# Diagonal scores of a gated linear recurrence: from 32 small matmuls per head to an elementwise product and four column sums

**Profile.** The page is one execution under the profiler, slowest core; times in us unless marked ns, Lnnn a source line. Parts: engine busy times, 40 slices in busy tenths (PEclk is TensorE's granted clock), DMA queues, the critical chain, the costliest instruction groups (busy, mean ns, idle before and its releaser), DMA issues.

```text
span 1198.5 us, 24092 instructions
## 1 busy us (share of the span) xinstructions
PE 1169.3 (98%) x9718; PEld 1129.2 (94%) x9718; DVE 815.0 (68%) x1498; ACT 508.3 (42%) x850; POOL 180.3 (15%) x152
## 2 busy tenths in 40 slices
PE   8999999999899999999999999999999999999996
PEld 8998889998798999999999999999999999999995
DVE  6995777557887557798627863686458844786547
ACT  5411212436755446665314541355125521554335
POOL 5210000100000244200210021001200030001365
PEclk9999999999899999999999999999999999999998
DMA  8441223527444411411372127222731255122503
GB/s 298 117 123 50 83 84 122 179 61 222 118 124 165 178 36 40 139 37 46 91 256 90 55 64 273 103 60 55 240 133 55 56 180 193 54 56 61 206 25 119
DMA packets 84815, 139.31 MB, mean 116 GB/s; under 512 B 26360, under 2 KB 52504, under 8 KB 84696
## 3 DMA queue, kind: packets, MB, share of 16 engines
q1 hardware_dynamic: 84704, 137.77, 35.8%
HBM read 97.89 MB, written 40.03 MB: 115 GB/s over the span
## 4 chain that ended last, share of the span: by engine, by line
PE 86%; DVE 7%; ACT 2%; issue 2%; DMA 2%; SPq 1%; POOL 0%; POOLq 0%; ACTq 0%; DVEq 0%
PE psum L1984 31%; PE psum L1668 16%; PE psum L1956 15%; PE psum L1687 6%; PE psum L2067 5%; PE psum L1745 3%; PE psum L1657 1%; DVE R L2594 1%; PE psum L1798 1%; PE psum L1780 1%; DMA raw<-in_w_up 1%; PE psum L1793 1%; DMA raw<-in_w_units 1%; PE psum L1865 1%; PE psum L1827 1%
## 5 line engine op out<-in xcount | busy, mean ns | idle before, releaser
L1984 PE MATMUL psum<-XH,wh 128*128 128x258 f32 x640 | 181.4, 283 | 3.0 <-DVE TR L2599 1.5
L1984 PE MATMUL psum<-XH,wl 128*128 128x258 f32 x640 | 181.0, 283 | 0.0
L1984 PE MATMUL psum<-TR,wh 128*128 128x258 f32 x640 | 180.9, 283 | 0.0
L1984 PE MATMUL psum<-XL,wh 128*128 128x258 f32 x640 | 179.8, 282 | 0.0
L1598 POOL TENSOR_TENSOR wl<-raw,wh 128x512 fp32r<-128x512 f32 (+2 forms) x36 | 57.7, 1606 | 567.7 <-ACT wh L1273 557.1
L1984 PEld LDWEIGHTS psum<-XH,wh 128*128 128x128 f32 x640 | 121.0, 189 | 3.7 <-issue 3.7
L1956 PE MATMUL psum<-AH,wl 128*128 128x344 f32 x384 | 123.1, 320 | 0.0
L1956 PE MATMUL psum<-AL,wh 128*128 128x344 f32 x384 | 123.1, 320 | 0.0
L1956 PE MATMUL psum<-AH,wh 128*128 128x344 f32 x384 | 122.8, 320 | 0.0
L1984 PEld LDWEIGHTS psum<-XL,wh 128*128 128x128 f32 x640 | 121.5, 190 | 0.0
L1984 PEld LDWEIGHTS psum<-XH,wl 128*128 128x128 f32 x640 | 120.9, 189 | 0.0
(11 more groups left out here) (413 smaller groups left out, 2807.3 us busy)
## 6 DMA issues: line engine op xcount, KB each, us to landing
raw<-in_w_up SPq DMA_DIRECT2D x44, 512.0 KB, 4.1
ub<-rscr SPq DMA_DIRECT2D x16, 516.0 KB, 5.0
rscr<-ub SPq DMA_DIRECT2D x16, 516.0 KB, 3.2
raw<-in_w_dn SPq DMA_DIRECT2D x32, 256.0 KB, 3.4
raw<-in_w_units SPq DMA_DIRECT2D x15, 512.0 KB, 4.8
fscr<-st SPq DMA_DIRECT2D x10, 516.0 KB, 3.0
R<-in_xT SPq DMA_DIRECT2D x8, 516.0 KB, 6.5
RS<-rscr SPq DMA_DIRECT2D x8, 516.0 KB, 4.4
```

The lines of the kernel that those rows point to most:

```text
L1984: ins = nc.tensor.matmul(psum[:, bank, 0:QW], a[:, k * P:(k + 1) * P], x, start=(start and p_ == 0), stop=(stop and p_ == 2), skip_group_c ...
```

**Starting point.**

- time, median of 3 runs: 1200.25 us (1199.51 to 1201.22)
- span of the profiled execution: 1198.5 us
- PE (TensorE matmul) busy: 1169.3 us, 98%
- DVE (VectorE) busy: 815.0 us, 68%
- ACT (ScalarE) busy: 508.3 us, 42%
- chain that ended last: PE 86%, DVE 7%, ACT 2%, issue 2%, DMA 2%

**Reference program.**

```python
def step(S, inp):                       # one chunk
    qc, lfc, kc, vc = inp
    b = jnp.cumsum(lfc, axis=1)
    diff = b[:, :, None] - b[:, None]
    decay = jnp.where(causal, jnp.exp(jnp.where(causal, diff, 0.0)), 0.0)
    scores = jnp.einsum('bthd,btshd,bshd->btsh', qc, decay, kc)
    o = (jnp.einsum('btsh,bshe->bthe', scores, vc)
         + jnp.einsum('bthd,bhde->bthe', qc * jnp.exp(b), S))
    ...
```

**Patch.** Level 0 is now computed as level 1 is. VectorE multiplies K and Q elementwise, over all 1024 tokens, times 128, into the tile KTQ, behind the product of neighbours; TensorE sums it over the partitions with `ones_rms` (filled with 1/128) in four matmuls of 256 columns, one to each column group, where there were 32 matmuls of 32 columns. Levels 0 and 1 stand next to each other in the order and both wait for `qp_ready`; the parts that stood between them now stand behind level 1. The extension by the first decay, which VectorE did after TensorE's level 1, is done before level 0's copy.

```diff
 SLOTS = [
-    ("1 1", "2", "2", "2 load+ 1", "2 s0", "sig+ 2 vb", "2 a+ 1", "2 b+"),
-    ("2 kt", "1 kv 1", "1 o save 1", "1 ms0 1 load+ ms1", "1 s0 ms2 1", "1 vb sig+ f0 1", "1 f1 a+ 1 y", "f2 2 b+"),
-    ("1 kt x gelu0", "1 kv 1 gelu1", "1 o save gl0", "ms0 1 ms1 gelu2 load+ gl1 gelu3", "1 s0 gl2 ms2 q3 gl3", "1 sig+ f0 f1 f2 glu 2", "2 a+ vb 1", "1 b+"),
-    ("1 kt 1", "1 kv 1 mld0", "2 o save", "1 ms0 1 ms1 f0", "1 s0 1 ms2 mld1 f1 f2", "2 z out 2 zh 1 zl mld2 wload", "1 mix0 1 mix1", "1 ml0 vb ml1 mix2 1 ml2"),
+    ("", "1 1 2", "2", "2 load+ 1", "2 s0", "sig+ 2 vb", "2 a+ 1", "2 b+"),
+    ("", "2 kt 1 kv 1", "1 o save 1", "1 ms0 1 load+ ms1", "1 s0 ms2 1", "1 vb sig+ f0 1", "1 f1 a+ 1 y", "f2 2 b+"),
+    ("", "1 kt x gelu0 1 kv 1 gelu1", "1 o save gl0", "ms0 1 ms1 gelu2 load+ gl1 gelu3", "1 s0 gl2 ms2 q3 gl3", "1 sig+ f0 f1 f2 glu 2", "2 a+ vb 1", "1 b+"),
+    ("", "1 kt 1 1 kv 1 mld0", "2 o save", "1 ms0 1 ms1 f0", "1 s0 1 ms2 mld1 f1 f2", "2 z out 2 zh 1 zl mld2 wload", "1 mix0 1 mix1", "1 ml0 vb ml1 mix2 1 ml2"),
 ]
...
+        def diagonal():
+
+            return KTQ[:, 0:TP]
...
-                    if l == 0:
-                        pe.wait_ge(kf_ready, c + 1)
-                    elif l == 1:
+                    if l <= 1:
                         pe.wait_ge(qp_ready, c + 1)
...
                     if l == 0:
-                        for i in range(NC):
-                            for j in range(CH // SB):
-                                t = slice(i * CH + SB * j, i * CH + SB * j + SB)
-                                last = nc.tensor.matmul(u.ps[block_of(j), i * SB:(i + 1) * SB], K[c % 2][:, t], Q[c % 2][:, t],
-                                                        start=True, stop=True)
+                        own = diagonal().rearrange("p (c j x) -> p c j x", j=CH // SB, x=SB)
+                        for j in range(CH // SB):
+                            last = nc.tensor.matmul(u.ps[block_of(j), 0:NC * SB].rearrange("p (c x) -> p c x", x=SB),
+                                                    ones_rms[:, 0:SB], own[:, :, j, :], start=True, stop=True)
...
-                    me(TS(K[h % 2][:, :], K[h % 2][:, :], oml[:, h:h + 1], None, ALU.mult), kf_ready)
+                    me(TS(K[h % 2][:, :], K[h % 2][:, :], oml[:, h:h + 1], None, ALU.mult))
...
-                me(STT(neighbours(h), k0, float(P), q1, ALU.mult, ALU.mult), qp_ready)
+                me(STT(neighbours(h), k0, float(P), q1, ALU.mult, ALU.mult))
+                if h == 0:
+                    dve.wait_ge(ys_out, 16 * HEADS)
+                    dve.wait_ge(s5_out, 16 * HEADS)
+                me(STT(diagonal(), K[h % 2][:, 0:TP], float(P), Q[h % 2][:, 0:TP], ALU.mult, ALU.mult), qp_ready)
+                me.sync()
...
+                if l == 0:
+                    extend(h, LEVELS[0])
                 ps, fr = use(("level", h, l))
...
-                extend(h, hh)
+                if l > 1:
+                    extend(h, hh)
```

More of the change, by code:

```diff
@@ L581, in layer @@
         fq_in, (sg_in, s0_in, hp_saved, hs_saved) = two("fq_in"), sems("sg_in s0_in hp_saved hs_saved")
-        sig_done, sg_done, kf_ready, qp_ready, lv_ready = sems("sig_done sg_done kf_ready qp_ready lv_ready")
+        sig_done, sg_done, qp_ready, lv_ready = sems("sig_done sg_done qp_ready lv_ready")
         sf_ready, sq_ready, rms_e, o_full, o_out = sems("sf_ready sq_ready rms_e o_full o_out")
```

**Forecast.** TensorE, running in order, was taken to set the pace; stalls of 13.8 us less 1.2 (cheaper level 0), 1.2 (key transposes) and 2 (other waits) gave 9.4 us slower, about 1209.6 us; predicted 1209.5, between 1204 and 1214.

**After the run.** Run time went up by 1.4%.

The kernel with the change took 1216.52 us (1214.34 to 1220.99), the kernel before beside it 1199.88 us (1198.81 to 1201.22): 1.0138 times as long, 95% interval 1.0125 to 1.0152, some 16.6 us slower. I had said 1209.5 us, between 1204 and 1214. The way was right, the size was not.

The account below looks back on a forecast made before the run.

Parts of the forecast that it names:

- The sum: Whole kernel: stalls of 13.8 us less credits of 1.2, 1.2 and 2 us, so 9.4 us slower.
- waits less what they give back: Whole kernel: net loss of 9.4 us, after the credits for cheaper level 0 and for other waits that go.
- my 13.8: TensorE at level 0: sum in us of its stalls for VectorE's products over heads 0 to 3.
- Head 3's wait: TensorE at level 0 of head 3: stands 4.1 us, until the new product is ready at about 335.4.
- my cut to 3.9: Level 0 of head 2: 4.5 us read from the trace, taken as 3.9 since earlier stalls let VectorE catch up.
- Heads 0 and 1: TensorE at level 0 of these heads: stands 3.2 us in head 0 and 2.6 us in head 1.
- The cheaper level 0: Level 0 matmuls on TensorE: about 0.64 us instead of 0.76; with one switch less, 0.3 us per head saved, 1.2 in all.
- one switch less between groups: TensorE at level 0: about 0.2 us saved per head, part of the 0.3 us per head.
- The waits given back: TensorE's later waits on VectorE: 1.2 us at the key transposes and an estimated 2 us of others go.
- The 1.2 us at the key transposes: TensorE's waits on the diagonal copy: 0.79 us in head 2, 1.2 with head 3, would go.
- VectorE's early extension: First extension no longer waits for TensorE, so VectorE is ahead in later levels and some of TensorE's waits go.
- The outcome on the other side: Whole kernel: stalls only bring forward some 10 us of existing waits, cheaper level 0 stays a gain: 1197 us; faster had chance 0.07.

**Why the prediction was wrong in size.**

The main cause of the slowdown was forecast: level 0 used to need only K and could start at once; after the change TensorE stands at it until VectorE has finished the decayed queries, the neighbour product and the new product, four times, 16.05 us in the profiled execution (3.04, 2.40, 4.49 and 6.12). That such a wait alone makes a kernel slow was shown by the kernel before with only its wait at level 0 put behind the neighbour product: 1211.74 us against 1199.16 beside it. With one or two parts (of nine projection matmuls each) per head moved from behind the two levels to ahead of them, the change took 1207.45 us instead of 1216.52.

What failed, point by point:

- **The sum had no term for the clock.** I took each wait at its length. But behind the waits TensorE's granted clock was 0.50, 1.2 GHz, for up to some 6 us of work: the neighbour sums ran 0.65 us instead of 0.43, the new level 0 1.08 instead of 0.64. With dummy matmuls in the waits, which left level 0 as late as it was (3.2, 2.6, 4.7 and 6.3 us), the clock stayed at 2.4 GHz behind all four and the kernel took 1210.70 us, 5.8 us less than the change. This is most of the 7.0 us that my 1209.5 was short. It is the low clock of the whole stretch and not of these four waits alone: in the profiled execution of the change the clock also fell behind three shorter waits, and with the dummies behind only one of those. The page of the Trainium skill titled TensorE: Matmul & The Clock Gate, Part 1, says that the array gets half its clock when it has been idle. The trace agrees.
- **The rest, waits less what they give back, came to 11 us where I had said 9.4.** That is the dummy kernel's 1210.70 against 1199.54 us of the kernel before beside it. So my 1209.5 us was close to the time of a kernel whose clock does not fall behind the waits. In the profiled execution the four waits came to 16.05 us, 2.3 more than my 13.8.
- **Head 3's wait was read from a place where it was hidden.** I gave it 4.1 us by the distance between level 0 and the neighbour product in the trace of before; it was 6.12. In the trace of before TensorE had stopped for 3.39 us in a late level of head 2, for no wait that the profile shows, and run at the low clock after it, so it came late to head 3 and VectorE seemed nearer. In the kernel before with only its 32 matmuls replaced by four, the stop was missing and the distance between level 0 and the end of the neighbour product was 5.11 us instead of 2.81; with the 1.2 us of the new product that gives 6.3, near the 6.12 measured. With the product put first on VectorE, also without the stop, the wait in head 3 was 3.60 us, where the reading of the trace of before gave 1.4. Head 2 was read as 4.5, which came out at 4.49; my cut to 3.9, for VectorE catching up, was wrong. Heads 0 and 1 were right (3.2 and 2.6 said, 3.04 and 2.40 measured).
- **The cheaper level 0 was credited with 1.2 us, 0.3 per head; no gain was measured.** Its 0.64 us against 0.76 was sized rightly, but with the four matmuls alone put into the kernel before it took 1200.69 us against 1200.70 (interval of the ratio 1.000 to 1.002). In that trace TensorE waits longer for VectorE, 3.0 instead of 1.2 us at the key transposes. The larger part of the credit, 0.2 us per head for one switch less between groups, comes with the adjacency of the levels, and no run shows it alone.
- **The waits given back, credited with 3.2 us, came about in another form.** TensorE's idle time in the four heads' stretch, beside the four new waits, fell by 3.9 us (10.2 to 6.3). The 1.2 us at the key transposes did go, but 1.1 us of the sum was luck, no effect of a VectorE that is ahead: the stop of 3.39 us went too, and a wait of 2.3 us for VectorE took its place one level later. That VectorE's early extension gives something back was not shown: made late again, the kernel took 1217.90 us, an interval that holds the change's time.
- **The product on VectorE costs something even off level 0.** Alone in the kernel before, ahead of the neighbour product, it made 1204.30 us, 1.0038 times before, as the diagonal copy behind it frees a bank for the key transposes later (3.7 us of waits instead of 1.2), with low clock behind the longer of these waits. I had counted it only inside the waits at level 0. In the change, 16.6 us are thus an order that costs about 11 by itself, low clock included (1210.39 us with the old matmuls and no product), and a product that lengthens the waits and the low clock, the other 6.

The outcome on the other side, 1197 us because TensorE only brings forward waits that it has anyway, did not come: of the 16.05 us only the 3.9 were given back, and in the kernel before with nothing but its wait at level 0 moved, 10.1 us of new waits cost 12.6.

No kernel run here was faster than the kernel before; the nearest with the whole new level 0 was the one with the product first and the old order, 1205.19 us.

**What to carry to other kernels.**

An early, cheap visit that needs little is worth keeping early: it gives the leading engine something to do while another prepares, and a saving of 0.1 us in it is not worth a later need. When TensorE is to wait, count its wait and then the work that it does behind it at the low clock; here waits that cost 11 us net brought 5.8 us of the other. And before reading a distance between two engines from a trace, look whether a stop of the leading one, which another version of the kernel may not have, has shortened it.

**What the runs showed that I had not expected.**

Waits as short as 2.40 us (head 1 of the kernel after) were followed by the low clock. Its windows, in the same columns as above:

```profile
254.00:256.00 2.00, 0.97 (x7) 0.68 (x5) 1.93 (x3) 1.92 (x2) 0.00 (x0) 1.00 0.15 62
256.00:258.00 2.00, 0.63 (x8) 0.40 (x12) 1.97 (x3) 0.00 (x0) 0.00 (x0) 0.76 1.07 262
258.00:260.00 2.00, 2.00 (x20) 1.39 (x9) 1.97 (x3) 0.00 (x0) 0.00 (x0) 0.50 0.96 322
```

The length of a wait does not settle it. The same wait of 1.63 us, ahead of the same two matmuls, stands in the traces of before and after; before, the clock stays up behind it (timeline, then the window after it):

```profile
360.86 0.82 PE L1877 MATMUL psum<-KTQ,ones_rms 128*128 128x344 f32 x2 [1.63 <-ACT KTQ L1215]
...
364.00:366.00 2.00, 2.00 (x15) 2.00 (x14) 1.39 (x3) 1.95 (x4) 0.00 (x0) 1.00 0.00 0
```

After, it falls:

```profile
381.64 0.82 PE L1878 MATMUL psum<-KTQ,ones_rms 128*128 128x344 f32 x2 [1.63 <-ACT KTQ L1219]
...
384.00:386.00 2.00, 2.00 (x9) 2.00 (x8) 0.62 (x3) 1.97 (x5) 0.00 (x0) 0.50 0.00 0
```

What decides between the two is open.

The kernel before stops inside one group of 64 equal matmul records for no wait that the profile shows. Its timeline:

```profile
312.51 0.63 PE L1827 MATMUL psum<-QK 128*16 128x16 f32 x57
...
316.54 0.25 PE L1827 MATMUL psum<-QK 128*16 128x16 f32 x7 [3.39 <-issue]
```

In the traces of the three experiments that also keep the 32 matmuls the same stop stands at the same place (its last 7 records behind it), of 3.19, 3.81 and 3.53 us; in those of the kernel after and of all the others, which have fewer TensorE instructions ahead of it, it is missing there. Two of these have a shorter one at another group of small matmuls, of 0.47 and 0.62 us. What it comes from is open.

An elementwise product of 128x1024 on GpSimd took 2.9 us and held up VectorE's extension beside it from 1.22 to 3.30 us, so an idle GpSimd was no free place for it.
